# Half of the modulation slabs rounded and mixed into gates and branches, with a new order behind the recurrence

### What does this kernel compute?

```python
def adaln(cond, w, b):
    return jax.nn.silu(cond) @ w + b
...
mod_lat = adaln(c, mod_w[i], mod_b[i])[:, None, :]
mod_ctx = adaln(c_ctx, mod_w[i], mod_b[i])[None, None, :]
sh1, sc1, g1, sh2, sc2, g2 = jnp.split(mod_lat, N_MOD, axis=-1)
```

### What was edited?

Of each layer's 24 modulation groups 12 stay as they were (10 in the recurrence, 2 behind it). The slabs of the other 12 are laid out in memory among those of the gates and of the branches, one after every two, and are rounded like them; the condition is split once into four columns (high and low for two conditions), eight fp32r matmuls a slab sum four rows, and the turning matmul folds high and low. No group is left beside the attentions. Pl is no longer updated by a product and VectorE: in levels 2 to 5 TensorE transposes X and ScalarE copies it to Pl. Behind the recurrence the first four index scores come ahead of the norm's sums, the norm's spread comes behind all values' transposes as before, and the splitting of the memory's raw input is put later on ScalarE and VectorE.

```diff
-MODS_IN = (15, 6, 3)
-MODS_TO = tuple(2 * sum(MODS_IN[:n]) for n in range(4))
+MODS_ALONE = 12
+MIXED = 36
+mixed_at = lambda i: 3 * (i // 2) + i % 2
...
+            def mixed_mod(l, name, q):
+                h = q // 3 + (MIXED // 3 if name == "branch" else 0)
+                n, half = l * MOD_GROUPS + MODS_ALONE + h // 2, h % 2
+                if half == 0:
+                    turn_mods(n - 1)
+                _, g0, _, _, _ = stream.phases[f"{name}{l}"]
+                slot = (stream.split[f"{name}{l}"] + q) % 3
+                pe.wait_ge(c.sem(f"slab_done{(g0 + q) % RING}"), (g0 + q) // RING + 1)
+                sums = mod_bank[0:4, MOD_COLS:2 * MOD_COLS]
+                for j in range(4):
+                    for a, rounded_w in enumerate(gates_w):
+                        last = mm(sums, cond4[:, 4 * half + j, :], rounded_w[:, slot, j * MOD_COLS:(j + 1) * MOD_COLS],
+                                  start=half + j + a == 0, stop=half == 1 and j == 3 and a == 1)
+                last.then_inc(c.sem("split_used"), 1)
...
                         last.then_inc(*te.filled(("ny", l, lev, g)))
+                        if lev > 1:
+                            pe.wait_ge(*te.take(("turn", l, lev, g)))
+                            ps = te.bank
+                            for i in range(4):
+                                last = nc.tensor.transpose(ps[:, i * P:(i + 1) * P], X[:, 4 * g + i, :], ident)
+                            last.then_inc(*te.filled(("turn", l, lev, g)))
                     for g in range(4):
+                        if lev > 1:
+                            pe.wait_ge(*c.empty(("turn", l, lev, g)))
...
-                        if lev < 5:
-                            pe.wait_ge(*te.take(("np", l, lev, g)))
-                            ps = te.bank
-                            for i in range(4):
-                                last = mm(ps[:, i * P:(i + 1) * P], Y[:, 4 * g + i, :], Pl[:, 4 * g + i, :], start=True, stop=True)
-                            last.then_inc(*te.filled(("np", l, lev, g)))
...
+                pe.wait_ge(*c.at("index_rope", l))
+                scores(0)
+                for j in range(2):
+                    sparse_values(j)
                 pe.wait_ge(*c.at("squared", ("o2", l)))
                 token_sums(te, k, ("o2", l), sq8, DNH, NP2)
+                for j in range(2, 4):
+                    sparse_values(j)
                 token_spread(te, k, ("o2", l), nrm, DNH, NP2, 2)
+                scores(1)
+                some_mods(l, MODS_ALONE - mod_next[l])
...
-                att_tensor(te, k, ("sa", l), sa_units(l), P_of, PT_of, ident, lambda u: some_mods(l, u < 11 and (u + 1) % 2))
+                att_tensor(te, k, ("sa", l), sa_units(l), P_of, PT_of, ident)
...
-                att_tensor(te, k, ("xa", l), xa_units(l), P_of, PT_of, ident, lambda u: some_mods(l, u < 6 and (u + 1) % 2))
+                att_tensor(te, k, ("xa", l), xa_units(l), P_of, PT_of, ident)
...
+                    for q in range(MIXED):
+                        if q % 3 == 2:
+                            mixed_mod(l, name, q)
+                            continue
+                        i = q - q // 3
...
+                        if lev > 1:
+                            act.wait_ge(*c.full(("turn", l, lev, g)))
+                            ps = c.bank(("turn", l, lev, g))
+                            af(Pl[:, 4 * g:4 * g + 4, :], ps[:, :].rearrange("p (a b) -> p a b", b=P), ACT.Copy).then_inc(*sc.emptied(("turn", l, lev, g)))
...
-                        if lev < 5:
-                            ins.then_inc(*ve.emptied(("nx", l, lev, g)))
-                            dve.wait_ge(*c.full(("np", l, lev, g)))
-                            ps = c.bank(("np", l, lev, g))
-                            ins = tt(Pl[:, s4, :], Pl[:, s4, :], per(ps), ALU.subtract)
-                            ins.then_inc(*ve.emptied(("np", l, lev, g)))
...
+def mixed(two, one):
+    return np.concatenate([two.reshape(-1, 2, P, SLAB), one[:, None]], axis=1).reshape(-1, P, SLAB)
```

More of the change, by code:

```diff
@@ L1368, in program @@
         tick = sb("tick", [P, 8])
-        mrow = sb("mrow", [2, 2, MOD_COLS])
+        mrow = sb("mrow", [4, 2, MOD_COLS])
+        cond4 = sb("cond4", [P, KT, 4], F32R)
+        fold4 = sb("fold4", [4, 2])
         eps = sb("eps", [P, 4])
@@ L1544, in program @@
             stream.add(f"sa{l}", dram["w_in"][l], 28, first=33, split=True)
-            stream.add(f"mod{l}0", dram["mod_w"][l], 2 * MODS_IN[0], first=MODS_TO[0])
+            stream.add(f"mod{l}", dram["mod_w"][l], 2 * MODS_ALONE)
             stream.add(f"mem{l}", dram["w_mem"][l], 16, split=True)
-            stream.add(f"mod{l}1", dram["mod_w"][l], 2 * MODS_IN[1], first=MODS_TO[1])
             stream.add(f"xq{l}", dram["w_in"][l], 8, first=61, split=True)
-            stream.add(f"mod{l}2", dram["mod_w"][l], 2 * MODS_IN[2], first=MODS_TO[2])
-            stream.add(f"gates{l}", dram["w_in"][l], 24, first=69, split=True)
-            stream.add(f"branch{l}", dram["w_branch"][l], 24, split=True)
+            stream.add(f"gates{l}", dram["w_gates"][l], MIXED, split=True)
+            stream.add(f"branch{l}", dram["w_branch"][l], MIXED, split=True)
             stream.add(f"out{l}", dram["w_out"][l], 8, split=True)
@@ L1567, in mod_slab @@
         def mod_slab(n, half):
-            l, i = n // MOD_GROUPS, 2 * (n % MOD_GROUPS) + half
-            part = sum(i >= m for m in MODS_TO[1:3])
-            return stream.phases[f"mod{l}{part}"][1] + i - MODS_TO[part]
+            return stream.phases[f"mod{n // MOD_GROUPS}"][1] + 2 * (n % MOD_GROUPS) + half
         def sa_units(l):
@@ L1652, in turn_mods @@
                     at = 2 * (n * (MOD_COLS // P) + i)
-                    last = nc.tensor.transpose(mod_bank[:, at:at + 2], mrow[0:2, n % 2, i * P:(i + 1) * P], ident[0:2, 0:2])
-                return last
+                    if n % MOD_GROUPS < MODS_ALONE:
+                        last = nc.tensor.transpose(mod_bank[:, at:at + 2], mrow[0:2, n % 2, i * P:(i + 1) * P], ident[0:2, 0:2])
+                    else:
+                        last = mm(mod_bank[:, at:at + 2], mrow[0:4, n % 2, i * P:(i + 1) * P], fold4[:, :], start=True, stop=True)
+                return last
+            def mixed_mod(l, name, q):
[12 more added lines that the diff above has]
+                last.then_inc(c.sem("split_used"), 1)
             def some_mods(l, count):
@@ L1838, in _, with scores, sparse_values @@
                     last.then_inc(*te.filled(("o", l, ch)))
-                pe.wait_ge(*c.at("squared", ("o2", l)))
-                token_sums(te, k, ("o2", l), sq8, DNH, NP2)
-                for j in range(4):
+                def scores(p):
+                    for j in range(4):
+                        pe.wait_ge(*te.take(("score", l, p, j)))
+                        ps = te.bank
+                        r = slice(64 * (j % 2), 64 * (j % 2) + 64)
+                        for i in range(2):
+                            last = mm(ps[:, i * T:i * T + P * (p + 1)], Bq[r, 24 + 2 * (j // 2) + i, p * P:(p + 1) * P], ixk[r, 0:P * (p + 1)], start=True, stop=True)
+                        last.then_inc(*te.filled(("score", l, p, j)))
+                def sparse_values(j):
                     kt, h0 = j // 2, 4 * (j % 2)
@@ L1849, in _ @@
                     last.then_inc(*te.filled(("svt", l, j)))
-                token_spread(te, k, ("o2", l), nrm, DNH, NP2, 2)
-                pe.wait_ge(*c.at("index_rope", l))
-                for p in range(NP2):
-                    for j in range(4):
-                        pe.wait_ge(*te.take(("score", l, p, j)))
-                        ps = te.bank
-                        r = slice(64 * (j % 2), 64 * (j % 2) + 64)
-                        for i in range(2):
-                            last = mm(ps[:, i * T:i * T + P * (p + 1)], Bq[r, 24 + 2 * (j // 2) + i, p * P:(p + 1) * P], ixk[r, 0:P * (p + 1)], start=True, stop=True)
-                        last.then_inc(*te.filled(("score", l, p, j)))
-                some_mods(l, MODS_IN[0] - mod_next[l])
+                pe.wait_ge(*c.at("index_rope", l))
+                scores(0)
+                for j in range(2):
+                    sparse_values(j)
+                pe.wait_ge(*c.at("squared", ("o2", l)))
+                token_sums(te, k, ("o2", l), sq8, DNH, NP2)
+                for j in range(2, 4):
+                    sparse_values(j)
+                token_spread(te, k, ("o2", l), nrm, DNH, NP2, 2)
+                scores(1)
+                some_mods(l, MODS_ALONE - mod_next[l])
                 split_gemm_tensor(te, stream, f"mem{l}", l, mem_w, mem_x, part=(0, 2), ready=lambda kk: c.at("raw_split", (("mem", l), kk)))
@@ L1881, in _ @@
                 pe.wait_ge(*c.empty(("mvt", l, 3)))
-                att_tensor(te, k, ("xa", l), xa_units(l), P_of, PT_of, ident, lambda u: some_mods(l, u < 6 and (u + 1) % 2))
[L1884 to L1892, removed]
```

(120 more changed lines are left out.)

### Where does the old version spend its time?

One profiled execution on the slowest core, in us unless ns is written; L12 is line 12 of the kernel. 1 busy time (PEld: TensorE's weight loads), 2 busy tenths in 40 slices (PEclk: granted clock), 3 DMA queues, 4 the chain that ended last, 5 costly groups with the idle time before them and its releaser, 6 DMA issues.

```text
span 3903.9 us, 62643 instructions
## 1 busy us (share of the span) xinstructions
PE 3710.5 (95%) x23884; PEld 3168.2 (81%) x23884; DVE 2337.3 (60%) x3651; ACT 1792.1 (46%) x2664; POOL 8.4 (0%) x16
## 2 busy tenths in 40 slices
PE   7999999999999999999989999999899999999997
PEld 7977779899997688999867999976787877776654
DVE  7565535756746464675644656523555555688887
ACT  6521344434642245355333444333444444577776
POOL 0000000000000000000000000000000000000000
PEclk9999999999999999999999999999899999999999
DMA  5431455454541354455311555530355555699996
GB/s 204 141 114 55 141 159 176 157 179 161 168 145 59 96 176 155 164 181 182 114 44 55 180 188 183 181 114 17 130 183 173 183 175 184 228 329 339 338 335 254
DMA packets 181891, 657.77 MB, mean 168 GB/s; under 512 B 20209, under 2 KB 22257, under 8 KB 181057
## 3 DMA queue, kind: packets, MB, share of 16 engines
q1 hardware_dynamic: 180576, 648.39, 49.7%
q0 software_dynamic: 1120, 6.67, 0.5%
HBM read 653.92 MB, written 1.05 MB: 168 GB/s over the span
## 4 chain that ended last, share of the span: by engine, by line
PE 87%; DVE 9%; ACT 3%; issue 2%; DMA 0%; DVEq 0%; ACTq 0%; POOL 0%; SPq 0%
PE bank L781 14%; PE bank L783 14%; PE bank L782 14%; PE bank L1154 6%; PE bank L1156 5%; PE bank L1155 5%; PE bank L1664 3%; PE bank L383 3%; PE bank L1178 3%; PE bank L1180 3%; PE bank L1179 3%; PE bank L603 2%; PE bank L624 1%; PE bank L348 1%; DVE moe_w_low L1277 1%
## 5 line engine op out<-in xcount | busy, mean ns | idle before, releaser
L1277 DVE TENSOR_TENSOR moe_w_low<-ring,moe_w_high 128x1024 fp32r<-128x1024 f32 x528 | 639.8, 1224 | 261.8 <-ACT moe_w_high L1217 254.2
L1217 ACT ACTIVATE moe_w_high<-ring 128x1024 fp32r<-128x1024 f32 x528 | 555.7, 1060 | 327.5 <-PE bank L1156 215.2
L820 DVE TENSOR_TENSOR gates_w_low<-ring,gates_w_high 128x1024 fp32r<-128x1024 f32 x244 | 296.6, 1223 | 210.9 <-ACT gates_w_high L805 210.9
L1154 PE MATMUL bank<-moe_w_high,picked_high 128*128 128x512 f32 (+4 forms) x968 | 390.2, 403 | 27.0 <-DVE moe_w_low L1277 26.9
L1156 PE MATMUL bank<-moe_w_high,picked_low 128*128 128x512 f32 (+4 forms) x968 | 383.0, 396 | 0.0
L1155 PE MATMUL bank<-moe_w_low,picked_high 128*128 128x512 f32 (+4 forms) x968 | 382.5, 395 | 0.0
L805 ACT ACTIVATE gates_w_high<-ring 128x1024 fp32r<-128x1024 f32 x244 | 257.0, 1056 | 243.0 <-PE bank L783 243.0
L781 PE MATMUL bank<-first_x_high,first_w_high 128*128 128x256 f32 x848 | 244.6, 288 | 1.3 <-DVE first_w_low L820 1.1
L782 PE MATMUL bank<-first_x_high,first_w_low 128*128 128x256 f32 x848 | 242.2, 286 | 0.0
L783 PE MATMUL bank<-first_x_low,first_w_high 128*128 128x256 f32 x848 | 242.1, 285 | 0.0
L1154 PEld LDWEIGHTS bank<-moe_w_high,picked_high 128*128 128x128 f32 (+4 forms) x968 | 164.6, 170 | 90.2 <-DVE moe_w_low L1277 31.6
(11 more groups left out here) (497 smaller groups left out, 9467.3 us busy)
## 6 DMA issues: line engine op xcount, KB each, us to landing
ring<-in_moe SPq DMA_DIRECT2D x528, 512.0 KB, 4.8
ring<-in_w_in SPq DMA_DIRECT2D x186, 512.0 KB, 3.5
ring<-in_w_ffn SPq DMA_DIRECT2D x132, 512.0 KB, 3.5
ring<-in_even_ffn SPq DMA_DIRECT2D x132, 512.0 KB, 3.5
ring<-in_mod_w SPq DMA_DIRECT2D x96, 512.0 KB, 3.5
ring<-in_w_branch SPq DMA_DIRECT2D x48, 512.0 KB, 3.5
ring<-in_w_mem SPq DMA_DIRECT2D x32, 512.0 KB, 4.2
ring<-in_even_in SPq DMA_DIRECT2D x20, 512.0 KB, 3.4
```

The source lines that it names most:

```text
L820: subtract(low[:, s % 3, :], ring[:, g % RING, :], high[:, s % 3, :], ALU.subtract)\
L1154: mm(out, xh, wh, start=i == 0, stop=False)
L1217: nc.scalar.activation(high[:, (s0 + q) % 3, :], ring[:, (g0 + q) % RING, :], ACT.Copy).then_inc(c.sem("high_ready"), 1)
L1277: tt(low[:, (s0 + q) % 3, :], ring[:, (g0 + q) % RING, :], high[:, (s0 + q) % 3, :], ALU.subtract)\
```

### What were the times without the change?

| what | value |
|---|---|
| median of three runs | 3904.61 us (3901.41 to 3906.77) |
| the profiled execution's own time | 3905.68 us |
| span of its trace | 3903.9 us |
| PE busy | 3710.5 us (95%) |
| DVE busy | 2337.3 us (60%) |
| ACT busy | 1792.1 us (46%) |
| mean granted clock | 0.979 |
| PE's share of the chain that ended last | 87% |

### What was predicted before the run?

TensorE was taken to bound the kernel, so TensorE time removed, added or opened as idle counts. The terms -15 + 55 - 36 - 34 + 4 sum to -26 us: forecast 3878 us, range 3855 to 3901 us.

### Did it help?

Run time went down by 0.92%.

The changed kernel takes 3867.76 us in the median (3866.52 to 3874.02, four runs), against 3905.12 us before (3901.41 to 3906.77) in the same rounds: a ratio of 0.9908, 95% interval 0.9892 to 0.9924, or 37 us less. The profiled execution has a span of 3864.7 us. Runs of one kernel spread by some us (22 further runs of the kernel before took 3897.99 to 3909.54 us), so a single trace can lie some us beside the median.

The account below looks back on a forecast made before the run.

Parts of the forecast that it names:

- The inverse: In both layers' inverse: 128 transposes replace the second factor's products, ScalarE's part hides behind TensorE; -15 us.
- The mixed groups: In gates and branches: twelve rounded modulation groups a layer at 2.3 us each, rounding hidden behind TensorE; +55 us.
- The stretch behind the recurrence: Up to the memory projection: three groups fewer and index scores filling the first wait; 18 us less a layer, -36 us.
- the attentions' term: Sparse and memory attention without groups: only 10 of 22 and 7 of 11 us back a layer; -34 us over both.
- the 4 us for a lower clock: Set against the attentions' gain: 4 us lost to a lower clock after idle time; +4 us in the sum.
- moving groups from beside the attentions does not pay by itself: Claim on the moved groups: the inverse and the stretch behind the recurrence carry the gain; +55 us against -34 us.
- The strongest way to the other side: Attentions nearly keep their length, branches stall on VectorE's extra rounding, groups paid twice: about 3918 us; chance of slower 0.12.

### Why was the prediction right, and which term was off?

The main cause of the measured outcome: TensorE sets the time of this kernel, and the change takes 40.1 us of busy time off it (3710.5 to 3670.4 us) while its idle time stays at 193 to 194 us in all; the time fell by 37 us. The idle time only moved: over both layers 9.1 us less behind the recurrence, 11.7 us more in the sparse attention. What makes the moved groups pay is their lower price: when they stay among gates and branches but are multiplied in fp32, a slab costs 1.82 us in place of 0.94 us and the kernel takes 3910.95 us, 43 us more than the changed kernel. With only the moved and rounded groups it took 3891.19 us, with only the new inverse 3892.36 us, with only the new order 3897.43 us, and the three gains sum to 38.2 us.

- The inverse was forecast at -15 us, with the products for the second factor taken out, transposes put in, and ScalarE's copies hidden. Measured in the traces: -14.5 us, and -14.0 us in the run that changed only this. The reason is right and the price of a transpose was luck: the 138 ns were read from the row of 496 instructions, which are the halves of the attentions' fp32 products (`out` in `att_tensor`) and no transposes. The attentions' transposes stand in another row of the kernel before, at 175 ns of busy time each (37.8 us for 216). Measured for the new ones were 150 ns of busy time (19.2 us for 128) and 0.11 us from start to start.
- The mixed groups were forecast to add 2.3 us each, +55 us in all, with the rounding hidden behind TensorE. Gates and branches grew by 55.8 us over both layers, 2.32 us a group, and TensorE's idle time there did not grow. Right.
- The stretch behind the recurrence was forecast at -18 us a layer. It lost 17.6 and 19.2 us. Right in size, though no term was given for its parts. With only the moved groups it lost 12.9 us, three groups at 4.29 us. With only the new order it lost 7.9 and 6.3 us, of which 3.2 us are waits that went; the rest is the same products in less time (32.95 and 34.57 us for 37.70) at a granted clock of 0.96 and 0.92 in place of 0.86. Whether the order brings the higher clock is not shown.
- The step that failed is the size of the attentions' term: 10 of 22 us back in the sparse and 7 of 11 us in the memory attention, less 4 us for a lower clock. Measured were 13.5 and 13.2 us, and 11.4 and 11.5 us: 49.7 us over both layers, the clock included, in place of 34 less 4. I read VectorE's 19.8 busy us of 40 as a chain that would take over. In the memory attention it did not: TensorE's own fp32 products fill 18.2 of 19.1 us, and what was taken out came back in full. In the sparse attention it did in part: TensorE waits for VectorE and ScalarE for 6.0 us of 23.2 us, where it had no idle time before, so 13.5 us a layer came back and not 10, of an estimated 22.5 us that the six groups held (3.75 us each by the starts in the trace before). No row stood behind the 4 us for a lower clock and no run shows them: the granted clock went from 1.00 to 0.93 in the sparse attention and stayed at 1.00 in the memory attention, and what that cost is within the spans.
- So the forecast that moving groups from beside the attentions does not pay by itself is half wrong. By these spans the sparse attention gives 13.4 us a layer for six groups that cost 13.9 us elsewhere: nothing won. The memory attention gives 11.5 us for three that cost 7.0 us. These two balances are worked out from the spans; no run moved the groups of one attention alone.
- The strongest way to the other side, attentions that keep their length and branches that stall on VectorE, did not come about: the attentions shrank by 49.7 us and the branches' idle time went from 3.4 to 2.7 us.

The forecast time was 10 us too high: the attentions' term alone would have put it 20 us lower, and about half of that did not arrive in the total. In the traces the untouched second block and the second layer's projections are 4 to 5 us longer each than in the trace before, which is of that size; why they vary is not shown. So it is partly luck that the total came so near.

### What carries over to other kernels?

Work that fills TensorE's gaps is only free as far as the gap is there without it: count the engine's own products in that stage before calling the filler free, as the memory attention shows with 18.2 us of its own work in 19.1 us. Where TensorE sets the time, look first at the price of a product: a small fp32 product whose weights pass near a stage that rounds them anyway can be had at half the TensorE time, paid with VectorE and ScalarE time that nobody waits for, as long as TensorE's idle time there does not grow (2.8 and 2.7 us in gates and branches). Moving it alone, without the lower price, gained nothing here.

### What did the runs show of the hardware?

The granted clock behind the recurrence differs from one profiled execution to the next. Between the recurrence and the first group behind it, the kernel after and the kernel before with only the new order run the same products with the same wait of 0.66 us, and take 16.85 and 13.60 us at a granted clock of 0.70 and 0.87, means over stretches of the two levels of 1.2 and 2.4 GHz. The windows of the kernel after and then of the kernel before with only the new order:

```profile
382.03:398.88 16.85, 16.19 (x98) 15.43 (x97) 7.29 (x14) 9.82 (x19) 0.00 (x0) 0.70 0.05 21
```

```profile
387.13:400.73 13.60, 12.94 (x97) 12.12 (x97) 7.30 (x14) 9.69 (x19) 0.00 (x0) 0.87 0.04 17
```

The products of the norm's sums alone took 6.03 us in one and 3.73 us in the other. So 3 us of such a stretch do not come from the products and waits in it, and a gain of that size in one stage of one trace is no evidence by itself.

A fp32 product of 256 columns costs 0.45 us here (two instructions, 3.61 us for the eight of a group), a rounded one 0.12 us by the starts: 3.8 times. The Trainium skill, "FP8 and Floating Point Precision", section "TensorE Precision Notes", says that true fp32 takes four passes through the array; the measured factor of 3.8 is close to that.

Four transposes of 128 x 128 in fp32 take 0.44 us from start to start and four fp32 products of the same shape 0.89 us, a factor of two. The Trainium skill, "TensorE: Matmul & The Clock Gate", section "Terms", calls the transpose mode four times faster for fp32; at this size the measurement decides: twice as fast.
